# Norms by token halves, channel sums by a product with ones, and a reordered start, in a two-layer flow-matching backbone

### What is the reference?

```python
def rmsnorm(x, g):
    xf = x.astype(jnp.float32)
    y = xf * lax.rsqrt(jnp.mean(jnp.square(xf), axis=-1, keepdims=True) + NORM_EPS)
    return (y * g.astype(jnp.float32)).astype(x.dtype)
...
h = rmsnorm(x, norm1_g[l]) * (1.0 + sc1) + sh1      # sh1, sc1, ...: adaLN of the condition
...                                                 # four mixers and their gates from h
x = x + g1 * (jnp.sum(gates * up, axis=2) @ w_o)
h2 = rmsnorm(x, norm2_g) * (1.0 + sc2) + sh2
a, b = jnp.split(h2 @ w_ffn_in, 2, axis=-1)
x = x + g2 * ((jax.nn.silu(a) * b) @ w_ffn_out)
...
y = rmsnorm(x, final_norm_g)
```

### Which lines change?

The sums over channels become products with a 128x128 matrix of ones, which leave the sum of each token in all partitions, so the transposes go; root and reciprocal are then taken of 128x640 values, by token halves, and kept in on-chip memory. The last channel tile of the map ahead of a norm is computed one token half after the other, and its residual and square are taken by halves. The last squares stand ahead of a weight copy on the scalar engine. At the start, the low halves of the first two weights come behind the first normalised tile, and 8 warming products stand where 14 stood. Three adaLN loads are issued by the scalar engine, where the sync engine issued them between weight loads.

```diff
+        rms = sqt[0]
...
-        WARM = 22, 14
+        WARM = 22, 8
...
-                sy.wait_ge(lin[1], gate0(l) + N_GATE)
-                last_group = {4: (sm, ld_m, 0), 5: (smc, ld_m2, 4), 6: (smc3, ld_m2, 7)}
...
+                if c == KD - 1:
+                    for h in range(2):
+                        for k in range(KD):
+                            act, w = BR if k < M_BR else H, slot_unit(WO_SLOT[c % 3], k)
+                            for i, (wi, ai) in enumerate(((0, 0), (0, 1), (1, 0))):
+                                mm = pe.matmul(lp[c % 2][:, h, 0:TH], w[wi], act[:, ai, k, h * TH:(h + 1) * TH],
+                                               start=k == 0 and i == 0, stop=k == KD - 1 and i == 2)
+                        mm.then_inc(o_done if h else half_done, 1)
+                    return
...
             def norm_sum(n):
...
-                for t in range(TILES):
-                    pe.matmul(ss[0][:, 0, t:t + 1], sqacc[:, t * P:(t + 1) * P], ones[:, 0:1], start=(t == 0), stop=False)
-                pe.wait_ge(sq, n * SQ + SQ)
-                for t in range(TILES):
-                    mm = pe.matmul(ss[0][:, 0, t:t + 1], sqt[1][:, t * P:(t + 1) * P], ones[:, 0:1], start=False,
-                                   stop=(t == TILES - 1))
-                mm.then_inc(nsum, 1)
-
-            def norm_spread(n):
-
-
-                pe.wait_ge(inverse, n + 1)
-                for t in range(TILES):
-                    mm = pe.transpose(sflat[0][:, t * P:(t + 1) * P], rt[:, t:t + 1].to_broadcast([P, P]), ident)
-                mm.then_inc(nbc, 1)
+                for h in range(2):
+                    pe.matmul(ss[0][:, h, 0:TH], ones, sqacc[:, h * TH:(h + 1) * TH], start=True, stop=False)
+                for h in range(2):
+                    if h == 0 and n:
+                        pe.wait_ge(sq_half, n)
+                    else:
+                        pe.wait_ge(sq, n * SQ + SQ)
+                    pe.matmul(ss[0][:, h, 0:TH], ones, sqt[1][:, h * TH:(h + 1) * TH], start=False, stop=True).then_inc(nsum, 1)
...
             def root(n):
 
-                act.wait_ge(nsum, n)
-                act.activation(rt, ss[0][:, 0, 0:TILES], ACT.Sqrt, bias=epst, scale=1.0 / DM).then_inc(nrt, 1)
+                for h in range(2):
+                    act.wait_ge(nsum, 2 * (n - 1) + h + 1)
+                    act.activation(rms[:, h * TH:(h + 1) * TH], ss[0][:, h, 0:TH], ACT.Sqrt, bias=epst, scale=1.0 / DM)\
+                        .then_inc(nrt, 1)
...
+                def last_squares(made, n):
+                    k = KD - 1
+                    act.wait_ge(x_half, n)
+                    act.wait_ge(sqs, n * SQS + k - 1)
+                    act.activation(sqt[k % 2][:, 0:TH], x[:, k, 0:TH], ACT.Square).then_inc(sq_half, 1)
+                    act.wait_ge(x_made, made)
+                    act.activation(sqt[k % 2][:, TH:T], x[:, k, TH:T], ACT.Square).then_inc(sq, 1)
+
                 root_table()
+                for t, ready, first in ((sm, ld_m, 0), (smc, ld_m2, 4), (smc3, ld_m2, 7)):
+                    n, first = t.shape[1], 8 * (AG_E + AG_L - 1) + first
+                    act.dma_start(t[:], adb[l, first:first + n].rearrange("c p k -> p c k")).then_inc(ready, 16)
                 for c in range(KD):
                     if c == KD - 1:
+                        last_squares(l * PER_X + KD, 2 * l + 1)
                         plain_hi(l, 1, 0)
+                        continue
                     squares(l * PER_X + c + 1, 2 * l + 1, c)
...
             def rstd_of(n):
 
-                ve.wait_ge(nrt, n)
-                ve.reciprocal(rt, rt).then_inc(inverse, 1)
-                ve.wait_ge(nbc, n)
+                for h in range(2):
+                    ve.wait_ge(nrt, 2 * (n - 1) + h + 1)
+                    ve.reciprocal(rms[:, h * TH:(h + 1) * TH], rms[:, h * TH:(h + 1) * TH]).then_inc(inverse, 1)
+                ve.wait_ge(inverse, 2 * n)
...
                         m = ve.scalar_tensor_tensor(out=xn[:, k, a:b], in0=x[:, k, a:b], scalar=am[:, which, k, c:c + 1],
-                                                    in1=sflat[0][:, a:b], op0=ALU.mult, op1=ALU.mult)
+                                                    in1=rms[:, a:b], op0=ALU.mult, op1=ALU.mult)
...
-            def residual(banks, k, gate):
+            def residual(banks, k, gate, halves_done=None, done=None):
 
                 for a, b, c in ((0, NCTX, 0), (NCTX, TH, 1), (TH, T, 1)):
+                    if done is not None and a in (0, TH):
+                        ve.wait_ge(*(done if a else halves_done))
...
+                    if done is not None and b == TH:
+                        m.then_inc(x_half, 1)
                 m.then_inc(x_made, 1)
...
-                    weight_lo((0, W_IN, 0, 0))
                     early_half(0)
-                    normed(0, 0, 0, 0, HK, lambda: weight_lo((0, W_IN, 0, 1)))
+
+                    def first_weights():
+                        for s in range(2):
+                            weight_lo((0, W_IN, 0, s))
+
+                    normed(0, 0, 0, 0, HK, first_weights)
```

More of the change, by code:

```diff
@@ L379, in build @@
         epst, nsg = st[:, 6:7], st[:, 8:10]
-        rt = st[:, 12:12 + TILES]
         xs = nc.dram_tensor("xs", (P, KD, T), F32, kind="Internal").ap()
@@ L424, in build @@
         inverse = sem("inverse")
-        nbc = sem("nbc")
         cond_ready = sem("cond_ready")
@@ L450, in build @@
         x_made = sem("x_made")
+        half_done, x_half, sq_half = sem("half_done"), sem("x_half"), sem("sq_half")
         h_made, t_made, t_hi, t_lo = sem("h_made"), sem("t_made"), sem("t_hi"), sem("t_lo")
@@ L793, in _ @@
                     row_weight(("o", l, c), wo[l, c])
[L794 to L797, removed]
                 sy.wait_ge(o_lo, base + 5)
@@ L1043, in outward, with halves_in_turn @@
                 n, last = GROUPS[g], fast(l, g, GROUPS[g] - 1)
+                def halves_in_turn(c):
+                    w = short[OUT_SLOT[c % 3]][n]
+                    for h in range(2):
+                        for k in range(n):
+                            for i, (wi, ai) in enumerate(((0, 0), (0, 1), (1, 0))):
+                                mm = pe.matmul(ps[:, OUT_BANKS[c % 2][h], 0:TH], w[:, wi, k * P:(k + 1) * P],
+                                               hidden_tile(k)[:, ai, h * TH:(h + 1) * TH],
+                                               start=k == 0 and i == 0, stop=k == n - 1 and i == 2)
+                        mm.then_inc(o_done if h else half_done, 1)
                 def steps(c, kk):
@@ L1072, in outward @@
                     pe.wait_ge(x_made, x_done(l, g, c - 2))
-                    steps(c, range(n))
+                    if c == KD - 1 and g == NG - 1:
+                        halves_in_turn(c)
+                    else:
+                        steps(c, range(n))
             def fill(l, p, place):
@@ L1286, in _ @@
                     early_quad(lp[0], 1)
-                    norm_spread(0)
                     turn_group(1, MODS_EARLY)
@@ L1292, in _ @@
                     norm_sum(2 * l)
-                    norm_spread(2 * l)
                     quad_in(1)
@@ L1376, in _ @@
                 norm_sum(2 * l + 1)
-                norm_spread(2 * l + 1)
                 quad_in(1, 2)
@@ L1410, in _ @@
             norm_sum(2 * L)
-            norm_spread(2 * L)
         @block.scalar
@@ L1817, in _ @@
                     if end:
-                        squares(x_done(l, g, KD - 1), 2 * l + 2, KD - 1)
+                        last_squares(x_done(l, g, KD - 1), 2 * l + 2)
             root(2 * L + 1)
@@ L2040, in residual @@
                                                 op0=ALU.mult, op1=ALU.add)
+                    if done is not None and b == TH:
+                        m.then_inc(x_half, 1)
                 m.then_inc(x_made, 1)
             def map_residual(l, c):
-                ve.wait_ge(o_done, l * PER_ITEM + c + 1)
-                residual((lp[c % 2][:, 0, :], lp[c % 2][:, 1, :]), c, 16)
-            def out_residual(l, g, c):
-                ve.wait_ge(o_done, out_item(l, g, c) + 1)
-                residual([ps[:, b, :] for b in OUT_BANKS[c % 2]], c, 40)
+                banks, done = (lp[c % 2][:, 0, :], lp[c % 2][:, 1, :]), (o_done, l * PER_ITEM + c + 1)
+                if c == KD - 1:
+                    residual(banks, c, 16, (half_done, 2 * l + 1), done)
+                else:
+                    ve.wait_ge(*done)
+                    residual(banks, c, 16)
+            def out_residual(l, g, c):
+                banks, done = [ps[:, b, :] for b in OUT_BANKS[c % 2]], (o_done, out_item(l, g, c) + 1)
+                if c == KD - 1 and g == NG - 1:
+                    residual(banks, c, 40, (half_done, 2 * l + 2), done)
+                else:
+                    ve.wait_ge(*done)
+                    residual(banks, c, 40)
             def channels(ap):
@@ L2503, in _ @@
             for k in range(KD):
```

(2 more changed lines are left out.)

### What did one profiled run look like?

The page is one execution under the profiler, slowest core; times in us unless marked ns, Lnnn a source line. Parts: engine busy times, 40 slices in busy tenths (PEclk is TensorE's granted clock), DMA queues, the critical chain, the costliest instruction groups (busy, mean ns, idle before and its releaser), DMA issues. The chain is left out here.

```text
span 2161.7 us, 35591 instructions
## 1 busy us (share of the span) xinstructions
PE 2109.6 (98%) x14809; PEld 1990.9 (92%) x14809; DVE 1369.6 (63%) x2200; ACT 803.9 (37%) x1228; POOL 233.4 (11%) x124
## 2 busy tenths in 40 slices
PE   8999999999999999999999999999999999999997
PEld 7988887888998999999989988888899899999997
DVE  5765655665448777777767275566644684857575
ACT  4223444443326333233332244444433442423242
POOL 0000000000002142314100000000000030514140
PEclk9999999999999999999999999999999999999999
DMA  6742321112341332322446233111134122232222
GB/s 257 282 170 82 127 82 41 58 50 74 108 167 59 118 119 80 126 92 105 150 160 222 73 119 114 55 50 50 50 110 159 69 74 84 78 98 71 76 84 74
DMA packets 75056, 227.86 MB, mean 105 GB/s; under 512 B 7440, under 2 KB 15248, under 8 KB 74768
## 3 DMA queue, kind: packets, MB, share of 16 engines
q1 hardware_dynamic: 74896, 225.59, 30.3%
HBM read 217.57 MB, written 6.55 MB: 104 GB/s over the span
## 5 line engine op out<-in xcount | busy, mean ns | idle before, releaser
L866 PE MATMUL ps<-H,wr 128*128 128x320 f32 x4128 | 660.2, 314 | 6.2 <-ACT tmp L1572 3.6
L866 PEld LDWEIGHTS ps<-H,wr 128*128 128x128 f32 x4128 | 610.2, 189 | 32.0 <-issue 22.7
L979 PE MATMUL ps<-HF,slot 128*128 128x320 f32 x3360 | 495.2, 309 | 0.2
L979 PEld LDWEIGHTS ps<-HF,slot 128*128 128x128 f32 x3360 | 493.0, 188 | 1.2 <-DVE two L1953 0.8
L1052 PE MATMUL ps<-G,short 128*128 128x320 f32 x2112 | 311.8, 309 | 0.0
L1052 PEld LDWEIGHTS ps<-G,short 128*128 128x128 f32 x2112 | 310.1, 188 | 0.8 <-issue 0.8
L1832 POOL TENSOR_TENSOR ws<-ws 128x1024 f32<-128x1024 f32 x40 | 102.3, 2559 | 1822.3 <-DMA ws<-wff 1577.7
L1929 DVE TENSOR_TENSOR slot<-ws,slot 128x1024 fp32r<-128x1024 f32 (+1 forms) x160 | 222.4, 1393 | 31.7 <-ACT slot L1479 30.4
L1479 ACT ACTIVATE slot<-ws 128x1024 fp32r<-128x1024 f32 (+1 forms) x160 | 151.2, 950 | 237.5 <-PE ps L979 134.3
L2038 DVE SCALAR_TENSOR_TENSOR x<-ps,mod,x 128x128 f32<-128x128 f32 (+2 forms) x240 | 90.6, 433 | 145.1 <-PE ps L1052 102.2
L1903 DVE TENSOR_TENSOR wr<-wst,wr 128x1280 fp32r<-128x1280 f32 (+2 forms) x96 | 138.3, 1442 | 69.2 <-ACT wr L1436 69.0
(11 more groups left out here) (196 smaller groups left out, 2272.5 us busy)
## 6 DMA issues: line engine op xcount, KB each, us to landing
ws<-wff SPq DMA_DIRECT2D x88, 512.0 KB, 4.3
wst<-wgu SPq DMA_DIRECT2D x64, 640.0 KB, 3.9
sm<-adb SPq DMA_DIRECT2D x20, 1024.0 KB, 6.9
wst<-win SPq DMA_DIRECT2D x24, 512.0 KB, 5.0
ws<-wfa SPq DMA_DIRECT2D x32, 384.0 KB, 3.3
bt<-bias SPq DMA_DIRECT2D x32, 320.0 KB, 3.4
ws<-wfb SPq DMA_DIRECT2D x32, 320.0 KB, 3.1
adae<-adb SPq DMA_DIRECT2D x8, 1024.0 KB, 15.3
```

The lines of the kernel that those rows point to most:

```text
L866: mm = pe.matmul(out[:, h, 0:TH], w[wi], act[:, ai, k, h * TH:(h + 1) * TH], start=first and i == 0, stop=last and i == 2)
L979: mm = pe.matmul(product_bank(n), slot[w][:, wi, at_:at_ + P], HF[:, form, ai, k, :], start=k == 0 and i == 0, stop=k == HK - 1 and i == 2)
```

### How fast was the old version?

| | us |
|---|---|
| median of 3 runs | 2165.72 (2164.54 to 2166.25) |
| the profiled execution's own time | 2163.51 |
| its span | 2161.7 |
| tensor engine busy | 2109.6 (98%) |
| vector engine busy | 1369.6 (63%) |
| scalar engine busy | 803.9 (37%) |

### Faster or slower?

The kernel needs nearly the same time, 0.37% more.

The kernel after takes 2173.96 us (median of 5 runs, 2172.99 to 2174.35), the kernel before 2165.72 us. The ratio is 1.0037, with a 95% interval of 1.0025 to 1.0048: the change costs 8.2 us. Each profile is of one execution: the one of before took 2163.51 us, the one of after 2172.99.

What follows compares the result with a forecast made beforehand. The tensor engine is busy 98% of the span, so only its waits can move. Terms of 0.9 + 5.6 + 1.5 = 8 us over 2165.7 gave a forecast of 2173 us, range 2165 to 2179.

Steps and rivals of the forecast that it cites:

- The mechanism: In the norms' vector and scalar chain, the reciprocal runs on 128x640 elements instead of 128x5; the first tile waits for both pieces.
- the price of the reciprocal: On the vector engine in each norm: about 5.9 ns an element, 2.05 us a half, 4.1 us a norm.
- The sum: Over the whole kernel: 0.9 + 5.6 + 1.5 = 8 us added to 2165.7 us.
- The second norms: In both layers' second norms, a 1.22 us low half comes between residual and reciprocals: +2.8 us each.
- The final norm: At the last norm, the first half's reciprocal starts some 1.3 us earlier, so the norm grows by about 0.9 us.
- The first norm of layer 1: At layer 1's first norm: +1.5 us.
- The start: Six warming products go, about 2.6 us of 6.21, but products soon wait for a transfer; counted as nothing.
- the product named in the forecast: At the start, the products behind the warming wait for a transfer landing at 36.57, so nothing is counted.
- the new queue: adaLN loads issued on another queue: ends no wait that the forecast sees.
- The other side: In the norms, reciprocal at fixed cost, about 0.5 us a half: 1 to 2 us off each, 2160 us; faster: chance 0.12.

### Why was the prediction right?

The forecast was 2173 us, slower by the price of a reciprocal over 640 elements; it came out at 2173.96. The mechanism and the price of the reciprocal held. That the total came within 1 us is in part luck, as single terms were off (below).

**The main cause.** The reciprocal of the norm's root now runs on the vector engine over 640 elements a partition, as two pieces of 2.12 us, in place of one of 0.19 us over 5 elements, and each norm's first tile waits for both. With the 5-column sums, reciprocal and transposes put back, and all else of the change kept, the kernel took 2162.27 us, 0.9982 of before where the change stands at 1.0037. With the reciprocal alone left out of the changed kernel (1.0 written in its place; the products with ones and the wide roots kept), the kernel took 2164.90 us, 0.9998 of before, and the final norm's chain from the last residual to the first normalised tile fell from 6.44 to 3.08 us. The chains from the last residual to the first normalised tile, in us, as differences of starts in the traces (one execution each):

| norm | before | after | 5 columns put back |
|---|---|---|---|
| layer 0, second | 4.62 | 7.37 | 4.55 |
| layer 1, first | 5.92 | 6.50 | 3.89 |
| layer 1, second | 4.61 | 7.37 | 4.78 |
| final | 4.69 | 6.44 | 3.83 |
| sum | 19.84 | 27.68 | 17.05 |

The chains grow by 7.84 us. The spans of the two executions differ by 9.4: 1.60 us more are tiles held up beside GpSimd, 0.80 lie behind the first norm of layer 1, and 0.60 were gained ahead of these norms. The medians differ by 8.2.

A single chain can differ by about 1 us with the granted clock, though its operations stay the same. With the old norms kept and only the start and the issue of the three loads changed, layer 1's first norm took 4.86 us, at full clock from 1092 to 1096 us, where it had taken 5.92, and the final norm 5.25, at half clock from 2152 to 2154 us, where it had taken 4.69. The sum of the four (19.48) hardly moved.

**The sum.** The forecast added 0.9 us for the final norm, 5.6 for the two second norms and 1.5 for layer 1's first norm to 8. Measured in the two executions, these are 1.75, 5.51 and 1.38; the tiles beside GpSimd, at nothing in the forecast, add 1.60. That is some 10 us; the 0.60 us gained earlier, and medians that differ by less than the two executions, bring it to 8.2.

**The price of the reciprocal.** It was put at 2.05 us for each half of the tokens, carried on from the 190 ns that 5 elements took and the 278 ns that 20 took. That is sixteen times the largest size measured, and it held: 2.12 us, or (2123 - 278) / 300 = 6.15 ns for each further element against the 5.9 assumed.

**The second norms.** The forecast was 2.8 us each in the chain, because the new order of the scalar engine lets a weight's low half of 1.23 us stand between the residual and the reciprocals; it measured 2.75 and 2.76. What the forecast left out is that the tiles behind read the norm's factor from on-chip memory now. While GpSimd sums weights, the first two took 2.79 and 2.65 us in place of 1.92, another 0.87 and 0.73 us. With these sums held back until the tiles are done, the two tiles took 1.94 us, but the kernel 2178.03, since the sums then met two low halves of split tiles (4.82 us, where one takes 0.83 otherwise). The order was the smaller part: with the copy and the low half behind the norm, each chain was 1.00 us shorter, of which the tiles beside GpSimd gave back 0.71 us in layer 0 and 0.51 in layer 1, and the kernel took 2172.54 us, not told apart from the change.

**The final norm.** The forecast said 0.9 us, and it measured 6.44 - 4.69 = 1.75. This step was a slip in the sum, not in its terms: a start of the reciprocal 1.3 us earlier (1.40 in the traces), 4.1 us of it in place of 0.19, and 0.8 us of transposes saved give 4.1 - 0.19 - 0.8 - 1.3 = 1.81.

**The first norm of layer 1.** The forecast said 1.5 us; the chain grew by 0.58, and up to the next norm the kernel after fell behind by 1.38 in all. In the kernel before this chain was longer than its sisters (5.92 us against 4.6 to 4.7): the ten one-column products on the last squares took 1.90 us there, and 1.28 us in the other norms, in a stretch at the half clock (mean granted clock 0.51 from 1093.6 to 1100.5 us). At full clock the same norm took 4.86 us (above), so its length there isn't its own. After, the low clock falls on the products behind the norm instead. These rows (busy time of each engine in a stretch; PEclk is the granted clock as a share of full speed) show the first 11 us of the products behind the norm, before and then after:

```profile
1100.50:1111.50 11.00, 10.30 (x71) 9.80 (x67) 10.84 (x25) 6.13 (x13) 0.00 (x0) 1.00 0.01 1
```

```profile
1104.00:1115.00 11.00, 10.95 (x58) 10.98 (x59) 11.00 (x24) 5.97 (x12) 0.00 (x0) 0.76 0.01 1
```

Before, 71 products ran in 11 us at full clock; after, 58, at a mean of 0.76, behind 5.84 us in which the tensor engine was idle. So the size came near the forecast by another road, which is luck.

**The start.** The forecast counted nothing, because the products behind the warming soon wait for a transfer. They did: right behind the shorter warming the tensor engine waited 3.13 us for a transfer, and the product named in the forecast started at 36.90 us where it had started at 36.57, in both after a wait for its transfer. With the start and the new queue alone on the old norms the kernel took 2166.79 us, 1.0007 of before (0.9997 to 1.0017).

**The other side.** The way to a faster kernel was a reciprocal at a fixed price of about 0.5 us a half, which gave about 2160 us. It measured 2.12 us. With the reciprocal left out the time was 2164.90, and 2162.75 with GpSimd's sums held back too, so even a cheap reciprocal would have gained less than was said: GpSimd's sums hold up the vector engine in the second norms as soon as the reciprocals no longer cover them (the first two tiles took 3.93 us there), and held back they hold up the low halves behind.

### What carries over to other kernels?

Price an operation by its elements a partition, from two sizes of the same operation in the trace: a form that saves products and transposes can lose it all by widening the one operation whose price for each element is six times that of an addition (6.15 ns against some 1.0, from 492 ns for 320 and 823 for 640 elements in the profile before). The rest of the change (halves, order, start and loads) was worth keeping with the narrow reciprocal: 0.9982 of the time before (0.9972 to 0.9991). The start and the loads alone gave 1.0007; halves and order weren't measured apart. When a factor moves from accumulator memory to on-chip memory, look at what GpSimd does beside its readers.

### What did the runs show of the hardware?

GpSimd's TENSOR_TENSOR on on-chip memory holds up some operations of the vector engine, and not others. Two multiply-adds of 128x320, which replaced the reciprocals in one run, took 2.71 us beside it (one of them 2.47, where the sum beside it took 2.49) and 0.56 us with the sums held back; two tiles with both tensors in on-chip memory took 3.93 us beside it and 1.94 us without; two low halves of 128x640 took 4.81 us beside it, and one 0.83 without. Tiles that read one tensor from the accumulator memory took 1.92 us beside it in the kernel before (and 1.92 without it, in layer 1's first norm), and the reciprocals took 4.16 us beside it and 4.17 us in the final norm.

The Trainium skill, page "GPSIMD Engine Reference", section "1. Specifications", says that GpSimd's interfaces to on-chip memory are shared with VectorE, with contention for VectorE's instructions with two inputs there or in a 2-port mode. The trace agrees as to the two inputs: 3.93 us against 1.92 us with one of them elsewhere, both beside GpSimd's sums. That the multiply-adds ran in such a mode no run here shows.

The granted clock fell to half in layer 0's second norm as the tensor engine waited 8.14 us for its first split tile. The first row of after shows the wait, at the end of its line. The second (the stretch's busy times, then the clock) shows 10 us at half clock; 5.49 us of products lie in it.

```profile
656.51 19.66 PE L956 MATMUL ps<-HF,slot 128*128 128x320 f32 x115 [8.14 <-DVE HF L2441]
...
652.00:662.00 10.00, 5.49 (x21) 5.52 (x22) 8.84 (x16) 7.83 (x15) 0.82 (x1) 0.50 0.01 2
```

Before, the wait was 1.35 us, and the mean clock over 650 to 662 us was 0.86. Another such stretch, around 196 us, is in the profile of before (0.86 over 190 to 202 us) and not in that of after (1.00), where the change does nothing. Across it the kernel after goes from 0.39 us behind (at 188 us) to 0.22 us ahead (at 205 us), a shift as large as the 0.60 us by which it is ahead at the first of the four norms. What sets this stretch is left open.
